# Asking for w_ada slabs one weight half later, and turning a parked unit in the first tile of the stage ahead of attention

**Profile.** One profiled execution on the slowest core, in us unless ns is written; L12 is line 12 of the kernel. 1 busy time (PEld: TensorE's weight loads), 2 busy tenths in 40 slices (PEclk: granted clock), 3 DMA queues, 4 the chain that ended last, 5 costly groups with the idle time before them and its releaser, 6 DMA issues. The chain is left out here.

```text
span 3200.8 us, 54765 instructions
## 1 busy us (share of the span) xinstructions
PE 3005.1 (94%) x22210; PEld 2786.3 (87%) x22210; DVE 1628.9 (51%) x3126; ACT 774.8 (24%) x1490; POOL 2069.9 (65%) x2491
## 2 busy tenths in 40 slices
PE   6899999999999999999988999999999989999996
PEld 1399889999998988889978999989999988887996
DVE  1256765744443544459966666675444442444112
ACT  1323332311111123320025342232111212233000
POOL 3175554577787785448876654555777778553886
PEclk9899999999999999999999999999999999999998
DMA  8521211233333431136651211122333232111223
GB/s 329 205 71 51 65 58 48 77 106 108 111 112 109 139 107 40 42 114 204 217 188 54 72 60 46 51 65 93 113 111 111 87 120 69 53 40 60 96 73 115
DMA packets 103565, 319.28 MB, mean 100 GB/s; under 512 B 16208, under 2 KB 25552, under 8 KB 102160
## 3 DMA queue, kind: packets, MB, share of 16 engines
q1 hardware_dynamic: 72576, 263.38, 25.6%
q10 hardware_dynamic: 30736, 52.40, 4.9%
HBM read 302.65 MB, written 13.08 MB: 99 GB/s over the span
## 5 line engine op out<-in xcount | busy, mean ns | idle before, releaser
L521 POOL TENSOR_SCALAR w_hi<-raw 128x256 fp32r<-128x256 f32 x1216 | 1070.3, 906 | 1064.7 <-PE projection L615 507.3
L528 POOL TENSOR_TENSOR w_lo<-raw,w_hi 128x256 fp32r<-128x256 f32 x1232 | 950.2, 803 | 6.3 <-ACT w_hi L1139 6.3
L613 PE MATMUL projection<-h_hi,w_hi 128*128 128x320 f32 x2304 | 743.3, 323 | 5.4 <-ACTq L1360 2.0
L615 PE MATMUL projection<-h_hi,w_lo 128*128 128x320 f32 x2304 | 713.8, 310 | 0.0
L614 PE MATMUL projection<-h_lo,w_hi 128*128 128x320 f32 x2304 | 713.8, 310 | 0.0
L568 PE MATMUL projection<-h_hi,w_hi 128*128 128x320 f32 x1984 | 620.8, 313 | 33.0 <-POOLq L533 24.7
L570 PE MATMUL projection<-h_hi,w_lo 128*128 128x320 f32 x1984 | 617.0, 311 | 0.0
L569 PE MATMUL projection<-h_lo,w_hi 128*128 128x320 f32 x1984 | 616.8, 311 | 0.0
L613 PEld LDWEIGHTS projection<-h_hi,w_hi 128*128 128x128 f32 x2304 | 436.5, 189 | 12.4 <-issue 9.0
L614 PEld LDWEIGHTS projection<-h_lo,w_hi 128*128 128x128 f32 x2304 | 436.7, 190 | 0.0
L615 PEld LDWEIGHTS projection<-h_hi,w_lo 128*128 128x128 f32 x2304 | 435.7, 189 | 0.0
(11 more groups left out here) (408 smaller groups left out, 4337.0 us busy)
## 6 DMA issues: line engine op xcount, KB each, us to landing
raw<-in_w_stream SPq DMA_DIRECT2D x308, 512.0 KB, 3.6
wide<-in_w_wide SPq DMA_DIRECT2D x128, 512.0 KB, 3.7
work<-in_w_ada SPq DMA_DIRECT2D x64, 512.0 KB, 4.9
work<-rows ACTq DMA_DIRECT2D x32, 320.0 KB, 4.0
xo<-rows ACTq DMA_DIRECT2D x32, 320.0 KB, 5.6
xo<-in_x ACTq DMA_DIRECT2D x1, 5120.0 KB, 16.5
work<-in_x ACTq DMA_DIRECT2D x16, 320.0 KB, 5.2
x_kept<-xo ACTq DMA_DIRECT2D x4, 1280.0 KB, 4.5
```

The costliest lines, as they stand in the source:

```text
L521: nc.gpsimd.tensor_scalar(w_hi[:, s, cs, :], raw[:, s, cs, :], 1.0, None, ALU.mult).then_inc(split_part, 1)
L528: nc.gpsimd.tensor_tensor(w_lo[:, s, cs, :], raw[:, s, cs, :], w_hi[:, s, cs, :].bitcast(F32), ALU.subtract).then_inc(split_part, 1)
L613: mm(o, w_hi[:, half, c, :], h_hi[:, k, hs], start=(k == 0), stop=False)
L615: last = mm(o, w_lo[:, half, c, :], h_hi[:, k, hs], start=False, stop=(k == KT - 1))
```

**Old kernel.**

| what | us |
|---|---|
| time, median of 3 runs | 3204.6 |
| lowest and highest | 3203.87, 3206.74 |
| the profiled execution's own time | 3202.72 |
| its span in the profile | 3200.8 |
| TensorE busy | 3005.1 (94%) |
| GpSimd busy | 2069.9 (65%) |
| VectorE busy | 1628.9 (51%) |
| ScalarE busy | 774.8 (24%) |
| granted TensorE clock, mean | 0.98 |

**Task.**

```python
def _modulate(x, cond, p):
    mod = jax.nn.silu(cond) @ p['w_ada'] + p['b_ada']
    shift, scale, gate = jnp.split(mod[:, None, :], 3, axis=-1)
    h = _rmsnorm(x, p['g_pre']) * (1 + scale) + shift
    return h, gate
...
    (qa, ka, va, za, ga, ba, cq, ckv, kr, zb,
     qc, kc, vc, oc, zc, ic, fc) = _split_proj(h, p['w_in'])
    out_a, s_gdn = _gdn_branch(qa, ka, va, za, ga, ba, p, ...)
    ckv_n = _rmsnorm(ckv, p['mla_kv_norm'])
    k, v = _mla_keys_values(ckv_n, kr, p)
    att = _block_attention(_mla_queries(cq, p), k, v)      # _mla_queries normalises cq
    out_b = att.reshape(b, l, W_B) * jax.nn.silu(zb)
    out_c, (cm, nm, mm) = _mlstm_branch(qc, kc, vc, oc, zc, ic, fc, p, ...)
    y = jnp.concatenate([out_a, out_b, out_c], axis=-1) @ p['w_out']
    x = x + gate * _rmsnorm(y, p['g_post'])
```

**Patch.** A slab whose pieces are read outside the output projection is asked for behind the third weight half after the one in which the last piece of its buffer's previous slab is due, where it was the second. In mla_in the first unit parked before it is turned in tile 5, not tile 7; `add_wide` for it goes ahead of the pieces of ride 5, from behind those of ride 6; and TensorE waits for "cq rstd" behind the projection of tile 7, not ahead of it. `wide_turn` of such a unit first waits for the end of VectorE's part of the mLSTM heads.

```diff
 for _i in range(len(UNITS) * KT // WIDE_KS):
-    _n = RIDE_AT[(_i - WIDE_SLOTS + 1) * WIDE_KS - 1] + 2 if _i >= WIDE_SLOTS else RIDE_AT[0] - 4
+    _n = RIDE_AT[0] - 4
+    if _i >= WIDE_SLOTS:
+        _n = RIDE_AT[(_i - WIDE_SLOTS + 1) * WIDE_KS - 1]
+        _n += 2 if _n % STREAM_HALVES >= OUT_AT else 3
     FETCH_BEHIND.setdefault(_n, []).append(_i)
 
 TURN_AT = {}
 for _l, _first in ((0, 0), (1, GATE_UNITS + NORM_UNITS)):
-    for _u, _j in enumerate((7, 10, 12)):
+    for _u, _j in enumerate((5, 10, 12)):
         TURN_AT[_l * STREAM_HALVES + MLA_IN_AT + 2 * _j] = _first + 1 + _u
...
             def wide_turn(u):
 
+                if u in HEAD_UNITS[1::2]:
+                    pe.wait_ge(s_mls.sems["dve"], (HEAD_UNITS.index(u) + 1) // 2 * H_C * s_mls.total["dve"])
                 pe.wait_ge(wide_copied, 2 * (u + 1 + sum(v <= u for v in HEAD_UNITS)))
...
                 for j in range(5, 15):
                     if j >= 7:
                         B.wait("act", f"taken{j - 2}")
-                    if j == 7:
-                        B.wait("act", "cq rstd")
                     if j == 10:
                         B.wait("act", "ckv rstd")
                     project(pj[j % 2], n0_ + 2 * j).then_inc(split_used, 1)
 
                     if j == 5:
                         B.wait("dve", "cq squares")
+                        pe.wait_ge(wide_added, first_unit + 2)
                         B.did(column_sums(wa, wt(8)), "cq sum")
                     if j == 7:
                         B.wait("dve", "ckv squares")
-                        pe.wait_ge(wide_added, first_unit + 2)
+                        B.wait("act", "cq rstd")
                         B.did(column_sums(wa, wt(7)), "ckv sum")
...
                     B.link(tt(wt(8), wt(8), wt(14 + 2 * (k % 2)), ALU.add), "cq squares")
+                add_wide(1 if l == 0 else GATE_UNITS + NORM_UNITS + 1)
                 rider.pieces(MIN_RIDE[l][5])
                 B.wait("act", "ckv squared1")
                 B.link(tt(wt(7), wt(14), wt(16), ALU.add), "ckv squares")
                 rider.pieces(MIN_RIDE[l][6])
-                add_wide(1 if l == 0 else GATE_UNITS + NORM_UNITS + 1)
```

**Outcome.** Run time went down by 1.1%.

The median fell from 3205.67 to 3168.91 us, a ratio of 0.9888 with a 95% interval of 0.9871 to 0.9905. The profiled execution took 3169.30 us with a span of 3167.5 us, against 3202.72 and 3200.8 us before.

The account below looks back on a forecast made before the run. TensorE was taken to bound the kernel. Gains of 16.3 (split waits), 6.1 (root waits) and 5 us (clock) make 27, less 2 us coming back: 3204.6 - 25 = 3179.6 us, range 3172 to 3192.

Parts of the forecast that it names:

- the split waits: In mla_in, TensorE's waits for GpSimd's split of the next weight half go but for two of about 0.5 us: 16.3 us.
- the two waits of 3 us for ScalarE's reciprocal root: In mla_in, once per layer: the root is needed only before the second column sum, so 3.1 + 3.0 = 6.1 us go.
- costs TensorE nothing new: In mla_in, the turn merely moves between tiles; the add ahead of ride 5 should find it done; no gain counted.
- the term for the clock: Granted clock of 0.97 over 175 us bounds its loss at 5.3 us a layer; half counted in each, about 5 us.
- smaller waits that might come back: Some 2 us of the summed gain of 27 us were expected to come back as smaller waits.
- The feared way to a slower time: Late slabs and slipping rides hold TensorE in eight mLSTM heads or cq/ckv splits: 3219 us; chance of slower 0.03.
- nothing in the heads: In the heads TensorE hardly waits, so no change was expected there.

**Why the prediction was right in direction and too small in size.**

The prediction was 3179.6 us, 25 us less than before, with a range of 3172 to 3192; measured were 3168.91 us. The main cause of the measured gain is the order in SyncE's queue. Before, SyncE stood at requests for slabs of `w_ada` until VectorE had freed a buffer, and the load of the weight half that GpSimd needed next stood behind them; TensorE then waited 9.9 and 7.4 us in the two layers for GpSimd's split of that half into `w_hi` and `w_lo`. With the later slab requests alone, the stage ahead of attention (mla_in) fell from 331.9 to 308.7 us over both layers and these waits to 0.5 us each, while the turn of the parked unit and the wait for the reciprocal root were still in their old places. That is 23.2 of the 32.9 us by which the whole change shortened the stage. The other 9.7 us need the later root wait as well: with it put back and everything else kept, the stage took 308.6 us.

- The prediction said that the split waits go but for two of half a microsecond (16.3 us). Right: 0.5 us is left in each layer.
- It said that the two waits of 3 us for ScalarE's reciprocal root go, since the root is needed a tile later. Right: they are gone, and putting that wait alone back brought 3.1 and 3.0 us back.
- Together it named 22.4 us of idle time; TensorE's idle time in the stage fell by 22.5 us.
- It said that the turn (sixteen one-column matmuls, moved from tile 7 to tile 5) costs TensorE nothing new, and counted no gain for it. Right: with the later slabs and the turn in tile 5, but the root wait in its old place, the stage took 308.6 us, against 308.7 us with the later slabs alone. VectorE no longer stands 16 us at the add that follows the turn in layer 0, but it meets the next wait for ScalarE earlier, as this row of the timeline after shows (in brackets the idle time before it and what ended it; before, it was 13.61 us):

```profile
1039.09 0.82 DVE L1937 TENSOR_TENSOR xo<-work 128x640 f32<-128x640 f32 x1 [20.70 <-ACT work L1127]
```

- The step that failed is the term for the clock. The prediction bounded its loss at 5.3 us a layer from the granted clock of 0.97, and then counted half, 5 us in all, and gave no reason for the half. The granted clock of the stage is 1.00 after, and the same matmuls kept TensorE busy for 10.4 us less (5.6 and 4.8 us in the two layers): about the whole bound, not half of it, was the size. With the later slabs alone it was 6.8 us less (301.6 against 308.4 us). With only the turn and the root wait moved it was none (309.0 us), though that removed 8.6 us of waits; so the clock does not come back in proportion to the waits.
- It took off 2 us for smaller waits that might come back, besides the 1.0 us of short ones. None came in this stage: with the weight half in time, GpSimd's split never waits for a load there, almost always for TensorE.
- In sum, 22.4 + 5 - 2 = 25 us were forecast, and 22.5 + 10.4 = 32.9 us came in this stage. Most of the miss, 7.9 of 10.7 us, is this difference.
- The feared way to a slower time, slabs landing late and holding TensorE at the parking of a unit in the mLSTM heads, did not come about: with the old requests kept in the heads, the ratio was 0.9891, against 0.9888 for the whole change. The prediction expected nothing in the heads; the profile after shows 3.5 and 2.6 us of split waits there against 0.8 us a layer before, but they did not return in three other runs, two of which had the later requests there too.

The medians fell by 36.8 us, the profiled executions by 33.4 us. The difference of 3.4 us was not traced: the four runs of the kernel before spread over 3.5 us, those of the kernel after over 6.8 us.

How the clock's loss hangs on the waits is seen in the run with only the slabs moved. Rows of its timeline around the remaining root wait (start, duration):

```profile
1025.58 0.39 PE L571 MATMUL projection<-h_hi,w_hi 128*128 128x320 f32 x1 [3.05 <-ACT work L1147]
1025.81 0.30 PE L572 MATMUL projection<-h_lo,w_hi 128*128 128x320 f32 x1
1025.95 0.31 PE L573 MATMUL projection<-h_hi,w_lo 128*128 128x320 f32 x1
...
1026.89 0.47 PE L573 MATMUL projection<-h_hi,w_lo 128*128 128x320 f32 x1
1027.15 0.47 PE L571 MATMUL projection<-h_hi,w_hi 128*128 128x320 f32 x1
1027.42 0.47 PE L572 MATMUL projection<-h_lo,w_hi 128*128 128x320 f32 x1
```

After the wait the matmuls first start 0.14 to 0.15 us apart, a microsecond later 0.26 to 0.27 us apart: the lower of the clock's two levels, 1.2 in place of 2.4 GHz. In this run the stage's matmuls took 150.84 us in layer 0, against 149.03 us with no such wait, so the one wait of 3.05 us cost 1.8 us more behind it, and the same again in layer 1.

**What to carry to other kernels.**

Where one queue issues both an urgent stream and a background stream, a request that must wait for a buffer holds all that stands behind it, as SyncE's did here for 106.3 us of one stage of 167.6 us; place it behind the urgent load that could go first, by when its buffer is due, and read its success from what the next engine waits for. Price a removed stall of the busiest engine with the clock behind it: compare busy time for the same instructions, not only the waits, and where a granted clock bounds the loss, give a reason before counting less than the bound. And look whether freed time of another engine only turns into its next wait.

**What the hardware showed unexpectedly.**

The same wait can cost the clock nothing or more than 2 us. In layer 0 before, the matmuls after the root wait of 3.06 us started 0.15 us apart almost at once, and no row up to the next wait, which ended at 1058.00 us, shows the lower level:

```profile
1033.32 0.38 PE L568 MATMUL projection<-h_hi,w_hi 128*128 128x320 f32 x1 [3.06 <-ACT work L1144]
1033.54 0.31 PE L569 MATMUL projection<-h_lo,w_hi 128*128 128x320 f32 x1
1033.68 0.31 PE L570 MATMUL projection<-h_hi,w_lo 128*128 128x320 f32 x1
...
1036.61 0.31 PE L569 MATMUL projection<-h_lo,w_hi 128*128 128x320 f32 x1
1036.76 0.31 PE L570 MATMUL projection<-h_hi,w_lo 128*128 128x320 f32 x1
```

In layer 1 before, the same wait of 3.04 us was followed by these rows of the timeline:

```profile
2575.93 0.61 PE L568 MATMUL projection<-h_hi,w_hi 128*128 128x320 f32 x1 [3.04 <-ACT work L1144]
2576.33 0.47 PE L569 MATMUL projection<-h_lo,w_hi 128*128 128x320 f32 x1
2576.60 0.47 PE L570 MATMUL projection<-h_hi,w_lo 128*128 128x320 f32 x1
...
2581.40 0.45 PE L570 MATMUL projection<-h_hi,w_lo 128*128 128x320 f32 x1
2581.67 0.33 PE L568 MATMUL projection<-h_hi,w_hi 128*128 128x320 f32 x1
```

Here 21 matmuls took 5.74 us, where 21 at 0.147 us, their distance at the higher level, take 3.09 us: 2.65 us lost behind one wait. The Trainium skill, in "TensorE: Matmul & The Clock Gate", section "Terms", puts the penalty at the throttled time times one minus the granted share of the clock; an estimate by that is half of 5.74 us, 2.9 us, and this trace nearly agrees with 2.65 us. An earlier wait does not tell the two cases apart, for a split wait had ended 11.9 us before the root wait's end in both layers, as these rows show, the first from layer 0 and the second from layer 1:

```profile
1021.42 0.41 PE L568 MATMUL projection<-h_hi,w_hi 128*128 128x320 f32 x1 [4.15 <-POOLq L533]
...
2564.05 0.42 PE L568 MATMUL projection<-h_hi,w_hi 128*128 128x320 f32 x1 [3.92 <-POOLq L533]
```

What makes the difference stays open.
